# Contributions, norms, split and first projection block by token tile, and the slot table by one-hot matmuls

**Profiler page.** One profiled execution on the slowest core, in us unless ns is written; L12 is line 12 of the kernel. 1 busy time (PEld: TensorE's weight loads), 2 busy tenths in 40 slices (PEclk: granted clock), 3 DMA queues, 4 the chain that ended last, 5 costly groups with the idle time before them and its releaser, 6 DMA issues. The chain is left out here.

```text
span 3041.2 us, 30967 instructions
## 1 busy us (share of the span) xinstructions
PE 2455.3 (81%) x11227; PEld 1764.5 (58%) x11227; DVE 1197.3 (39%) x2179; ACT 729.9 (24%) x1126; POOL 114.3 (4%) x157
## 2 busy tenths in 40 slices
PE   3999774966777778707999777888899989599997
PEld 2788632755222323206888565656778868488775
DVE  4401156352111111153342155544557641576623
ACT  3221225110000000022221112552144421244321
POOL 0000000002111111100000000000000000000000
PEclk9999887975899999955999867998899999799998
DMA  3011201450999999840124300003422332233232
GB/s 131 28 56 57 81 0 55 152 211 1 363 418 415 413 409 405 362 176 15 42 76 134 122 0 18 19 1 131 145 83 91 96 104 97 98 96 94 92 104 83
DMA packets 157884, 416.19 MB, mean 137 GB/s; under 512 B 21351, under 2 KB 66638, under 8 KB 141420
## 3 DMA queue, kind: packets, MB, share of 16 engines
q1 hardware_dynamic: 141164, 373.18, 32.9%
q0 software_dynamic: 16640, 41.98, 4.0%
HBM read 389.63 MB, written 45.38 MB: 143 GB/s over the span
## 5 line engine op out<-in xcount | busy, mean ns | idle before, releaser
L2262 PE MATMUL ps_up<-big_rounded,weight_ring_rounded 128*128 128x512 f32 x2112 | 497.0, 398 | 17.2 <-DVE weight_ring_rounded L2144 17.2
L2262 PEld LDWEIGHTS ps_up<-big_rounded,weight_ring_rounded 128*128 128x128 f32 x2112 | 399.4, 189 | 114.4 <-issue 9.1
L1210 PE MATMUL ps_hid<-big,gatheredT 128*64 128x512 f32 x1024 | 257.6, 661 | 80.1 <-DMA big<-in_moe_w_dram 78.8
L2385 PE MATMUL ps_down<-weight_ring_rounded,hidden_rounded 128*128 128x512 f32 x1056 | 251.0, 400 | 24.4 <-DVE weight_ring_rounded L2144 24.4
L2144 DVE TENSOR_TENSOR weight_ring_rounded<-weight_ring,weight_ring_rounded 128x1024 fp32r<-128x1024 f32 x132 | 160.4, 1222 | 239.6 <-ACT weight_ring_rounded L2138 238.2
L2385 PEld LDWEIGHTS ps_down<-weight_ring_rounded,hidden_rounded 128*128 128x128 f32 x1056 | 200.9, 190 | 74.5 <-DVE weight_ring_rounded L2144 25.3
L1210 PEld LDWEIGHTS ps_hid<-big,gatheredT 128*64 128x64 f32 x1024 | 89.0, 152 | 247.7 <-issue 245.9
L2138 ACT ACTIVATE weight_ring_rounded<-weight_ring 128x1024 fp32r<-128x1024 f32 x132 | 138.3, 1057 | 238.9 <-DMA weight_ring<-in_w_down_dram 173.9
L359 PE MATMUL ps_back<-weight_ring_rounded,big_rounded 128*128 128x512 f32 x768 | 183.7, 401 | 14.4 <-DVE weight_ring_rounded L315 14.4
L315 DVE TENSOR_TENSOR weight_ring_rounded<-weight_ring,weight_ring_rounded 128x2048 fp32r<-128x2048 f32 x32 | 73.0, 2290 | 288.4 <-ACT weight_ring_rounded L310 288.4
L359 PE MATMUL ps_mix_in<-big_rounded,weight_ring_rounded 128*128 128x512 f32 x768 | 181.6, 399 | 0.6 <-DVE dt L1664 0.6
(11 more groups left out here) (367 smaller groups left out, 2876.1 us busy)
## 6 DMA issues: line engine op xcount, KB each, us to landing
big<-in_moe_w_dram SPq DMA_DIRECT2D x192, 1024.0 KB, 19.5
weight_ring<-in_w_up_dram SPq DMA_DIRECT2D x176, 256.0 KB, 3.0
ada_piece<-in_w_ada_dram POOLq DMA_DIRECT2D x48, 512.0 KB, 4.2
weight_ring<-in_w_down_dram SPq DMA_DIRECT2D x88, 256.0 KB, 2.7
weight_ring<-in_gla_w_in_dram SPq DMA_DIRECT2D x12, 1024.0 KB, 5.1
weight_ring<-in_w_in_dram SPq DMA_DIRECT2D x12, 1024.0 KB, 5.1
big<-in_x_dram SPq DMA_DIRECT2D x16, 512.0 KB, 7.8
big<-contributions SPq DMA_DIRECT2D x16, 512.0 KB, 11.1
```

The costliest lines, as they stand in the source:

```text
L1210: last = pe.matmul(B.psU[rows_of_half(h), s, :].rearrange("p (w n) -> p w n", w=2), B.xT[s][:, k, rows_of_half(h)], m.w13[u][:, :, k, :], ...
L2262: last = pe.matmul(ps[:, 4 * s + n, :], R(weights[i][:, k, c * P:(c + 1) * P]), R(m.hT[j](2 * q + k)), start=(q == k == i == j == 0), stop ...
L2385: last = pe.matmul(ps[:, t, c, :], u[i][:, k, t * P:(t + 1) * P], R(weights[j][:, c, :]), start=(k == i == j == 0), stop=(k == FT - 1 and ...
```

**Timings so far.**

| what | before |
| --- | --- |
| median time of 3 runs | 3049.32 us (3045.57 to 3056.14) |
| time of the profiled execution | 3042.96 us |
| its span in the trace | 3041.2 us |
| PE busy | 2455.3 us (81%) |
| DVE busy | 1197.3 us (39%) |
| ACT busy | 729.9 us (24%) |
| POOL busy | 114.3 us (4%) |

**Reference program.**

```python
# mixture of experts: 64 experts, two per token
dest = pstarts[se] + (jnp.arange(n_asg) - starts[se])
slot_tok = jnp.full((n_slots,), n_tok).at[dest].set(stok)
slot_gate = jnp.zeros((n_slots,)).at[dest].set(sgate)
xs = x_pad[slot_tok].reshape(n_blocks, MOE_BLOCK, dm)
ys = (silu(xb @ w1[e]) * (xb @ w3[e])) @ w2[e]            # per block of one expert
out = jnp.zeros((n_tok + 1, dm)).at[slot_tok].add(ys * slot_gate)
x = rmsnorm(x + out, final_norm)                          # end of the first block
# second block
h = rmsnorm_2(x, norm_mix_w) * (1 + sc_m) + sh_m
z, xbc, dt_raw, q, k, v = jnp.split(h @ w_in, IN_SPLITS)  # 512, 1024, 8, 512, 512, 512 columns
dt = softplus(dt_raw + dt_bias)
```

**Change tried.** The router keeps the slot table on chip. The ranks come from two wide matmuls (over the sum of the earlier tiles, made by VectorE), and the table is a sum of 32 small matmuls of a slot one-hot with a code-weighted expert one-hot; the column sums of the modulation, which stood ahead of the ranks, are put in two halves around the table. The 16 scatters of the codes stay, for the extra blocks, but move into the expert stage behind the first two gathers. The weights of the second expert pair are loaded in the router. `combine` and the second `rms_to_channels` go; their work runs in `mixer_projections` over token tiles, software-pipelined with the V block of the projection, which comes first instead of last. The product for dt has its 8 columns as the stationary side and 512 tokens moving, with eight small transposes behind it. The norm's square roots are taken tile by tile; the extra SBUF buffers change places accordingly.

```diff
@@ router, sync
             for h in range(2):
                 load_expert(sp, m, a, h * PAIRS, h)
-            sp.wait_ge(scattered, 16 * 2 * TT)
+            sp.wait_ge(logits_ready, 1)
             for h in range(2):
-                sp.dma_start(m.scatter_idx[h * SLOTS:(h + 1) * SLOTS, :],
-                             m.codes[0:SLOTS * EXPERTS, :].rearrange("(s e) o -> s (e o)", s=SLOTS)[:, h * PAIRS:(h + 1) * PAIRS])\
-                    .then_inc(tables, 16)
-            sp.wait_ge(listed, 1)
-            sp.dma_start(m.info_dram, info_i[:, :]).then_inc(info_stored, 16)
...
+                load_expert(sp, m, a, 1 + h * PAIRS, 2 + h)
@@ router, tensor
+            pe.wait_ge(assigned, 1)
+            pe.matmul(psp[:, :, :], m.before[:, :], both[:, :, :], start=True, stop=False)
+            pe.wait_ge(summed_before, 1)
+            pe.matmul(psp[:, :, :], m.ones[:, :], earlier[:, :, :], start=False, stop=True)
+            pe.matmul(psc[:, :], m.ones[:, :], total[:, :], start=True, stop=True).then_inc(ranked, 1)
             pe.wait_ge(ada_arrived, 32)
...
+            for i, section in enumerate((m.gate_mix, m.gate_ffn)):
+                last = sum_to_columns(pe, m, psm[:, i * KT:(i + 1) * KT], section, ada_rows[0:1, i * D:(i + 1) * D])
+                if i == 0:
+                    for k in range(2):
+                        pe.wait_ge(placed, k + 1)
+                        for t in range(TT):
+                            for h in range(2):
+                                table = pe.matmul(pst[h * SLOTS:(h + 1) * SLOTS, :], slot_of[k][:, t, :],
+                                                  code_of[k][:, t, h * PAIRS:(h + 1) * PAIRS],
+                                                  start=(k == t == 0), stop=(k == 1 and t == TT - 1))
+                    table.then_inc(tabled, 1)
             last.then_inc(ada_summed, 1)
-            pe.wait_ge(assigned, 1)
-            for t in range(TT):
-                for s in range(t):
-                    pe.matmul(psp[:, t, :], m.ones[:, :], both[:, s, :], start=(s == 0), stop=False)
-                pe.matmul(psp[:, t, :], m.before[:, :], both[:, t, :], start=(t == 0), stop=True)
...
@@ router, vector, its end
-            dve.wait_ge(tables, 32)
...
+            dve.wait_ge(tabled, 1)
+            for h in range(2):
+                rows = slice(h * SLOTS, (h + 1) * SLOTS)
+                dve.tensor_scalar(empty[rows, :], pst[rows, :], 0.0, float(NOWHERE + 1), ALU.is_equal, ALU.mult)
+                dve.drain()
+                dve.scalar_tensor_tensor(m.scatter_idx[rows, :], pst[rows, :], -1.0, empty[rows, :], ALU.add, ALU.add)
+            dve.drain()
             code_tokens(dve, m.gather_idx[:, :], m.scatter_idx[:, :])
...
+            dve.wait_ge(ada_summed, 1)
+            shift_and_scale(dve, m, m.shift_mix, m.scale_mix, psm, "norm_mix_w_2")
@@ experts, gpsimd
             for j in range(2):
+                pool.wait_ge(cleared, j + 1)
                 pool.wait_ge(gi_ready, j + 1)
                 gather_tokens(pool, m, B, j, P).then_inc(gathered[j], 16)
+            for n in range(2 * TT):
+                pool.indirect_dma_start(m.codes, bass.IndirectOffsetOnAxis(m.slot_row[:, n:n + 1], 0), m.codes_i[:, n:n + 1],
+                                        None).then_inc(codes_scattered, 16)
@@ mixer_projections, sync
+            def contributions(t):
+                for k in range(2):
+                    sp.dma_start(part[:, 2 * (t % 2) + k, :], m.contrib[k * T + t * P:k * T + (t + 1) * P, :])\
+                        .then_inc(arrived[t % 2], 16)
...
+            for t in range(TT):
+                if t + 2 < TT:
+                    sp.wait_ge(added, t + 1)
+                    contributions(t + 2)
+                sp.wait_ge(normed, t + 1)
+                sp.dma_start(m.x2_dram[t * P:(t + 1) * P, :], x[:, t, :]).then_inc(x2_stored, 16)
@@ mixer_projections, tensor
+            def turn(t):
+                pe.wait_ge(scaled, t + 1)
+                if t >= 1:
+                    pe.wait_ge(full_made, 2 * t)
+                for k in range(KT):
+                    last = pe.transpose(ps[:, 6 + k // 4, k % 4 * P:(k % 4 + 1) * P], yn[:, t, k * P:(k + 1) * P], m.ident[:, :])
+                last.then_inc(turned, 1)
+
+            def values(t):
...
+                pe.wait_ge(low_made, t + 1)
+                for h in range(2):
+                    for k in range(4):
+                        for i, j in ((0, 0), (0, 1), (1, 0)):
+                            weights = (m.ring.high[h], m.ring.low[h])[j]
+                            last = pe.matmul(ps[:, t % 6, :], R(acts[i](4 * h + k)[:, t * P:(t + 1) * P]), R(weights[:, k, :]),
+                                             start=(h == k == i == j == 0), stop=(h == 1 and k == 3 and i == 1))
+                last.then_inc(ps_ready, 1)
+
+            turn(0)
+            turn(1)
+            for t in range(TT):
+                values(t)
+                if t + 2 < TT:
+                    turn(t + 2)
+            pe.wait_ge(ps_ready, TT)
+            for h in range(2):
+                m.ring.release(pe)
             pe.wait_ge(dt_split, 1)
-            for t in range(TT):
+            for half in range(2):
                 for k in range(KT):
                     for i, j in ((0, 0), (0, 1), (1, 0)):
-                        last = pe.matmul(psd[:, t, :], R(acts[i](k)[:, t * P:(t + 1) * P]), R(w_dt[j][:, k, :]),
+                        last = pe.matmul(ps[0:SH, 6 + half, :], R(w_dt[i][:, k, :]), R(acts[j](k)[:, half * HALF:(half + 1) * HALF]),
                                          start=(k == i == j == 0), stop=(k == KT - 1 and i == 1))
             last.then_inc(dt_ready, 1)
@@ mixer_projections, scalar
+            def root_of_squares(i, t):
+                act.activation(yn[:, t, :], x[:, t, :], ACT.Square, accum_out=ss[:, i, t:t + 1])
+                act.drain()
+                act.activation(root[:, i, t:t + 1], ss[:, i, t:t + 1], ACT.Sqrt, scale=1.0 / D, bias=eps[:, 0:1]).then_inc(rooted, 1)
+
+            def channels(t):
+                cols = slice(t * P, (t + 1) * P)
+                act.wait_ge(turned, t + 1)
+                for k in range(KT):
+                    src = ps[:, 6 + k // 4, k % 4 * P:(k % 4 + 1) * P]
+                    act.activation(low(k)[:, cols], src, ACT.Identity, bias=m.shift_mix[:, k:k + 1], scale=m.scale_mix[:, k:k + 1])
+                    if k % 4 == 3:
+                        act.drain()
+                        act.activation(R(m.b1[:, k - 3:k + 1, cols]), m.b4[:, k - 3:k + 1, cols], ACT.Copy).then_inc(full_made, 1)
...
+            for step in range(TT + 6):
+                if 0 <= step - 2 < TT:
+                    act.wait_ge(normed, step - 1)
+                    root_of_squares(1, step - 2)
+                if 0 <= step - 3 < TT:
+                    channels(step - 3)
+                if step < TT:
+                    act.wait_ge(added, step + 1)
+                    root_of_squares(0, step)
+                if 0 <= step - 6 < TT:
+                    values_out(step - 6)
@@ mixer_projections, vector
+            for step in range(TT + 3):
+                if step < TT:
+                    add(step)
+                if 0 <= step - 2 < TT:
+                    dve.wait_ge(rooted, roots_by(step, 1))
+                    invert(1, step - 2)
+                    dve.tensor_scalar(yn[:, step - 2, :], x[:, step - 2, :], inv[:, 1, step - 2:step - 1], None, ALU.mult)\
+                        .then_inc(scaled, 1)
+                if 0 <= step - 1 < TT:
...
+                    dve.wait_ge(rooted, roots_by(step - 1, 0))
+                    invert(0, step - 1)
+                    dve.scalar_tensor_tensor(x[:, step - 1, :], x[:, step - 1, :], inv[:, 0, step - 1:step], gain[:, :],
+                                             ALU.mult, ALU.mult).then_inc(normed, 1)
+                if step >= 3:
+                    low_part(step - 3)
@@ program
-            combine(nc, m, a)
         with nc.cleanup_on_exit():
-            rms_to_channels(nc, m, m.b4, m.b3, m.b4, lambda k: m.scale_mix[:, k:k + 1], lambda k: m.shift_mix[:, k:k + 1],
-                            high=m.b1)
             mixer_projections(nc, m, a)
```

More of the change, by code:

```diff
@@ L489, with __init__ @@
 class Modulation:
-    def __init__(self, nc, ctx, m, a, sections, sums):
-        self.piece = [ctx.enter_context(nc.sbuf_tensor(fresh("ada_piece"), [P, D], F32)) for _ in range(2)]
+    def __init__(self, nc, ctx, m, a, sections, sums, pieces=None):
+        self.piece = pieces or [ctx.enter_context(nc.sbuf_tensor(fresh("ada_piece"), [P, D], F32)) for _ in range(2)]
         self.loaded = [nc.alloc_semaphore(fresh("ada_loaded")) for _ in range(2)]
@@ L1009, in router @@
         both = sb("assigned", [P, TT, EXPERTS])
-        rank, dest = sb("rank", [P, 2, TT]), sb("slot_row", [P, 2 * TT], I32)
+        rank, code = sb("rank", [P, 2, TT]), sb("code", [P, 2, TT])
```

(135 more changed lines are left out.)

102 lines of the change are left out of this document (58 added, 44 removed).

**Outcome.** The edit saved 3.5% of the run time.

| what | before | after |
| --- | --- | --- |
| median | 3047.53 us (4 runs) | 2942.86 us (2937.19 to 2949.99, 4 runs) |
| ratio of after to before | | 0.9652, 95% interval 0.9622 to 0.9683 |
| span of the profiled execution | 3041.2 us | 2937.2 us |

The account below looks back on a forecast made before the run. Two chains, not throughput, were taken to bound the kernel where the change acts: router to first gather, and combine to projection. Savings of 29 and 58 us summed to 87 us, giving 2962 us, range 2938 to 2992.

Parts of the forecast that it names:

- The expert stage keeps its length and moves as a whole: Expert stage: DMA is 95% busy, so it ends later or earlier by exactly what its start moves.
- The 16 moved scatters: Code scatters, now in the expert stage: 20 us of POOL, ending before the third gather is wanted.
- The router's chain gets 29 us shorter: Router, from the assignment at 705.6: first gather issued near 736 instead of 764.9, 29 us saved.
- the 32 table matmuls: Router, between the two halves of the column sums: 8 us for the matmuls that build the table.
- From the gather to the first expert matmul nothing is saved: Between router and expert stage: the forecast counted savings only up to the gather, with no term behind it.
- The stretch from the contributions to the end of the projection gets 58 us shorter: Combine to projection: about 63 us saved with one block fewer, less 5 for waits between engines.
- some 8 us a tile: New tile pipeline: ACT is busiest, with two square sums with roots, ten evacuations and the value copy; PE needs about 7.
- 3 + 18 us: Ahead of the tiles in the new stage: 3 us for small loads, then 18 us of filling.
- The clock, the dt product and its turning: Projection: some first V matmuls at half clock; dt as 48 matmuls 11 to 20 us, then 4 of turning.
- the 18 us in the sum: Dt product and turning: V block ends near 1407, the other five blocks start near 1425.
- The sum: Whole kernel: 29 + 58, or 87 us saved, giving 2962 us; faster had chance 0.95.
- The way to end slower: Tile pipeline serial at about 20 us a tile, half clock, scatters holding up gathers: 3065 us; slower had chance 0.03.

**Why the time came out as it did.**

The main cause: two serial chains were shortened, one ahead of a stage that is paced by DMA and one ahead of a stage paced by matmuls, and nothing downstream had slack to swallow either. The first, from the token assignment to the first gather, went from 59.3 to 25.5 us. The second, from the last expert scatter to the end of the projection, went from 411.3 to 337.5 us (17.8 + 121.6 + 271.9 against 23.5 + 89.0 + 225.0). Alone, the new router took the kernel from 3045.5 to 3019.4 us and the new tile pipeline to 2978.5 us; the gains of 26 and 67 us make 93, against 105 for both, which their intervals (each 8 us or so to either side) allow.

What the prediction said, step by step:

- *The expert stage keeps its length and moves as a whole.* Right. From its first matmul to its last scatter it took 527.9 us before, 528.1 with the old router under the new pipeline, 528.6 with the new router alone, and 528.3, 528.7 and 531.4 in three kernels with both, with DMA at 95 or 96%. The 16 moved scatters were to be over before the third gather is wanted; they were not: with the new router alone the third gather went out right behind the last of them, at 755.9 us, where its index was made at about 752, but the stage took no longer.
- *The router's chain gets 29 us shorter.* Right in kind, a little short: 31.6 us with the new router alone, 33.8 us in the changed kernel. The term that was clearly too large is the 32 table matmuls, put at 8 us: they ran from 713.8 to 717.4 us, 3.6 us. The ranks, put at 4 us, took 4.6, the second half of the column sums, put at 8 us, 8.3, and the way from there to the gather, put at 2 us, 3.0. The first half, also put at 8 us, took 8.3 us with the new router alone, at a clock of 0.50; in the profile of the changed kernel it took 6.0 us, 3.4 of them at 0.99, and that is the 2 us between the two measurements. The other three profiles with this router do not have it, so it is not a gain to count on.
- *From the gather to the first expert matmul nothing is saved.* The sum has no term for it, and 2.9 us came from it: the first transpose started 4.4 us behind the gather's issue, against 7.3 us. It goes with the router: 4.3 us with the new router alone, 7.3 us with the new pipeline alone. The likely reason is that the second pair's weights are now loaded in the router: in this stretch DMA moved 418 GB/s before and 114 after. No run moves those loads by themselves.
- *The stretch from the contributions to the end of the projection gets 58 us shorter.* Right in kind, too small by 16 us at the projection's end and by 10 us at the end of the kernel. The step that failed in size is the pace of the tiles, put at "some 8 us a tile" on ScalarE for all eight. The V matmuls of successive tiles started 8.2 us apart at first, partly at half clock, 8.1 and 7.8 us in the two steps in which ScalarE had two square sums and a V copy beside the evacuations, and 6.0 to 6.5 us in the other four: 7.05 us in the mean. So the price was right for a tile with all of ScalarE's work, and few tiles have all of it. From the first addition to the end of V it was 75.7 us instead of 86. The filling ahead of the first V matmul, put at 3 + 18 us, took 20.4.
- *The clock, the dt product and its turning.* Some V matmuls were to run at half clock, dt was to take 11 to 20 us and the turning 4. Of the V matmuls only those of the first tile had the low clock (mean granted clock 0.77 over its 8.2 us); from 1320 us on it was 1.00, dt took 11.2 us and everything until the blocks 13.3 us, which is 5 us less than the 18 us in the sum.
- *The sum.* 105 us against 87; in the spans 104.0: 5 more in the router, 3 behind the gather, 10 in the second chain with what is given back behind it, 2.5 us ahead of the first changed instruction, less 3.5 us in the expert stage. The last two are not the change's doing, as other kernels with the same code there show. The median, 2942.9 us, lies 5 us above the lowest time forecast, 2938 us, and that it does not lie lower is partly luck: the stages behind the projection, which no term of the sum covers, gave back 5.5 us.
- *The way to end slower: each tile passes its ten hand-overs alone, at about 20 us a tile, and the code scatters hold up the gathers (3065 us).* The tiles came 7.05 us apart. Putting the V matmuls behind the last tile cost 25 us in the median (2968.3 us) and 33 us in the stage, so the overlap exists and holds most of V's 47 us. One gather did wait for the scatters, and it cost nothing that can be seen.

Where the 74 us of the second chain come from, by the runs: with the dt product in its old narrow form the changed kernel took 2966.4 us, 24 us more; with V not overlapped, 2968.3 us, 25 us more. The wide form put into the kernel before took it from 3043.0 to 3020.4 us. The rest, 17 to 25 us by the stage times and the medians, is left to the merging of three functions: norms and additions that no longer wait for all eight tiles. No run takes that part by itself, so it is argued from the remainder.

The wide form is what the Trainium skill, page "TensorEngine Tiling (Array Packing)", section "When to Use Tiling", names as swapping the stationary and the streaming side when the right side has at most 64 free columns. The trace agrees, without the column tiling that goes with it there: 192 matmuls of 8 columns took 41.1 us and 48 of 512 columns 11.2 us.

Two stretches were longer than before. The first addition comes 23.5 us behind the last scatter instead of 17.8: in the new stage VectorE stands behind the split of the small dt weights, which ends at 1291.4 us because it waits for four small loads that are issued behind the contributions, the last at 1287.0. And the state space stage, whose code did not change, took 147 us instead of 138, at a lower granted clock (0.60 against 0.70); behind it 3.5 us came back, so that 5.5 us are left at the end. Whether the change causes that is open (last section).

**What to carry to other kernels.**

Look for the stretch ahead of a saturated stage: in these traces the chain's microseconds there counted in full, while the 16 scatters moved into the saturated stage left its length within 1 us in three of four kernels. Give a product with a handful of output columns the wide side as the moving one. And when a long vector pass feeds a matmul stage, start the matmuls by tile: it hid 33 of 47 us here, and brought the unit to full clock before the products that follow.

**What the runs showed of the hardware.**

A stream of narrow matmuls lost the granted clock that it started with, although the records show PE without a gap. With the narrow dt product behind the V block the clock was 1.00 for its first 4 us, 0.59 for the next 4 and 0.50 for the other 29, in which PE is busy for 29.00 us of 29.00. The Trainium skill, page "TensorE: Matmul & The Clock Gate", section "What's actually happening", has the gate follow how busy the engine has been; here the busy share of the records was full and the clock fell, so the measurement decides: the busy share in the records does not foretell the clock. The wide product in the same place, beside the same loads of the next weights, had 1.00 throughout its 13.3 us with the turning. In the kernel before, which has 0.50 under the narrow product throughout, the wide one alone raised it from 0.50 to 0.97.

The state space stage, the same code in all seven kernels and without DMA, ran at two paces. Windows over it, of the kernel before and then of the changed one:

```profile
1733.00:1871.00 138.00, 107.40 (x509) 85.20 (x510) 80.56 (x143) 17.34 (x24) 0.00 (x0) 0.70 0.00 0
```

```profile
1623.00:1770.00 147.00, 117.94 (x510) 93.15 (x511) 80.75 (x143) 17.34 (x24) 0.00 (x0) 0.60 0.00 0
```

With the new router alone it took 135 us at 0.73; with the tile pipeline alone 149 us at 0.59, with narrow dt 154 us at 0.53, with V behind 146 us at 0.62, and with wide dt in the kernel before 149 us at 0.59. So in these traces it is slow wherever the stage ahead of it was touched, and keeps its pace in the two kernels where that stage is as before. VectorE's busy time in it is the same to 0.2 us in the kernel before and the changed one, the matmul unit's is not.

That the kernels differ in this is not shown, though: each has one profile, and the clock also differs between executions of one kernel. The four executions with the new router alone took 3006.8, 3014.4, 3024.5 and 3024.8 us at mean granted clocks of 0.886, 0.884, 0.877 and 0.877; those of the changed kernel 2937.2 us at 0.895 to 2950.0 us at 0.886. The profile with the new router alone, with its 135 us, is of the execution of 3006.8 us; the profiles with narrow dt and with wide dt in the kernel before, with 154 and 149 us, are of executions of 2975.7 and 3028.0 us, where the others of the same kernels took 2959.1 to 2972.1 and 3017.8 to 3020.5 us. So part of the difference between the kernels may be one between executions. Why the clock differs is open, and no run was made to settle it. It is worth 8 to 16 us in this stage.
